# A ring of twelve 2 MB weight slots instead of eleven in a two-layer mixer and expert kernel

### What is the reference?

```python
for layer in range(2):
    i = layer // 2
    if layer % 2 == 0:   # latent attention beside forgetting attention
        x = x + even_mixer(rmsnorm(x, ln_mix_e[i]), w_in_e[i], ln_q_e[i], w_uq_e[i],
                           ln_kv_e[i], w_ukv_e[i], b_f_e[i], w_out_e[i])
    else:                # retention: 4 heads, q and k of 256, v and gate of 512
        x = x + odd_mixer(rmsnorm(x, ln_mix_o[i]), w_in_o[i], w_out_o[i])
    x = x + hier_moe(rmsnorm(x, ln_ffn[layer]), w_rg[layer], b_rg[layer], w_re[layer],
                     b_re[layer], w_gate[layer], w_up[layer], w_down[layer])
return rmsnorm(x, ln_f)
...
# in hier_moe: best group of 4, then the two best of its 8 experts; every expert e of the 32:
hid = jax.nn.silu(xb @ w_gate[e]) * (xb @ w_up[e])   # 1024 -> 512
return hid @ w_down[e]                               # 512 -> 1024
```

### What does the change do?

The ring gets a twelfth slot, 16 KB in each partition. The room comes from GpSimd's scratch for its own transfers, now set to 1024 bytes, and from the area of temporaries, 4696 floats before and 4416 now. The table of which unit goes to which slot is new for both expert stages and for the retention mixer, whose temporaries move with it. The first expert unit of layer 0 is issued straight after the masks, ahead of the output projection's weights, without a wait; in the retention mixer four expert units instead of three follow the first loads.

```diff
-RING = 11
+RING = 12
...
         AT_A = RING * UNIT
-        NA = 4696
+        NA = 4416
...
-        ring = at(0, "ring", [P, RING, UNIT])
+        ring = [at(s * UNIT, f"ring{s}", [P, UNIT]) for s in range(RING)]
...
-        sT = at(AT_A + 4096, "sT", [P, 384])
-        odd = at(9 * UNIT, "odd_consts", [P, NODD])
-        gain_o = at(9 * UNIT + 2048, "gain_final", [P, D])
-        raw = at(9 * UNIT, "residual_turned", [P, DC, SEQ])
-        vr = at(9 * UNIT + 3072, "vr", [P, TC, RV])
-        sq_odd = at(10 * UNIT, "squares_odd", [P, 4, 2 * SEQ])
-        sg = at(10 * UNIT, "sg", [P, TC, RV])
-        yr = at(10 * UNIT + 1024, "yr", [P, TC, RV])
-        yh = at(10 * UNIT + 2048, "y_high", [P, 4, SEQ], F32R)
-        yl = at(10 * UNIT + 3072, "y_low", [P, 4, SEQ], F32R)
+        sT = at(2 * UNIT + 2048, "sT", [P, 384])
+        odd = at(2 * UNIT, "odd_consts", [P, NODD])
+        gain_o = at(10 * UNIT, "gain_final", [P, D])
+        raw = at(2 * UNIT, "residual_turned", [P, DC, SEQ])
+        vr = at(2 * UNIT + 3072, "vr", [P, TC, RV])
+        sq_odd = at(4 * UNIT, "squares_odd", [P, 4, 2 * SEQ])
+        sg = at(4 * UNIT, "sg", [P, TC, RV])
+        yr = at(4 * UNIT + 1024, "yr", [P, TC, RV])
+        yh = at(4 * UNIT + 2048, "y_high", [P, 4, SEQ], F32R)
+        yl = at(4 * UNIT + 3072, "y_low", [P, 4, SEQ], F32R)
...
-        y_last = at(AT_A + 4160, "y_last", [P, SEQ])
-        g_last = at(AT_A + 4416, "g_last", [P, SEQ])
+        y_last = at(AT_A + 3904, "y_last", [P, SEQ])
+        g_last = at(AT_A + 4160, "g_last", [P, SEQ])
...
-        ODD_RAW, ODD_HIGH = (6, 4, 2, 8), (3, 5)
+        ODD_RAW, ODD_HIGH = (11, 8, 3, 5), (0, 9)
 
         def odd_parts(j):
             return ODD_HIGH[j % 2], ODD_RAW[j % 4]
...
-        MOE_SLOTS = ((2, 8, 3, 5, 10, 1, 7, 0, 9, 6, 4), (1, 7, 0, 6, 4, 2, 3, 10, 8, 5, 9))
+        MOE_SLOTS = ((11, 2, 8, 3, 5, 10, 1, 7, 0, 9, 6, 4), (10, 1, 7, 6, 11, 8, 3, 0, 4, 5, 9, 2))
...
             sp.dma_start(masks[:, :], consts[:, NFIXED:]).then_inc(masks_in, 16)
-            wo = w_out_e[0].rearrange("(u c p) n -> u p c n", u=2, c=4)
-            sp.wait_ge(pe_s, PE.at("Z1"))
-            sp.dma_start(tall(EVEN_SLOT[6]), wo[1]).then_inc(even_here[6], 16)
-            sp.wait_ge(pe_s, PE.at("QF1"))
-            sp.dma_start(tall(EVEN_SLOT[5]), wo[0]).then_inc(even_here[5], 16)
-
...
+            load_expert_part(0, 0)
+            wo = w_out_e[0].rearrange("(u c p) n -> u p c n", u=2, c=4)
+            sp.wait_ge(pe_s, PE.at("Z1"))
+            sp.dma_start(tall(EVEN_SLOT[6]), wo[1]).then_inc(even_here[6], 16)
+            sp.wait_ge(pe_s, PE.at("QF1"))
+            sp.dma_start(tall(EVEN_SLOT[5]), wo[0]).then_inc(even_here[5], 16)
             left_at = ("KF1", "S7", "VF1", "VF1", "O3", "U0", "U0", "OUT0:3", "O7", "OUT0:3", "OUT0:3")
-            for u in (0, 2, 3, 1, 4, 5, 6, 8, 7, 9, 10):
-                sp.wait_ge(pe_s, PE.at(left_at[u]))
+            for u in (1, 3, 4, 2, 5, 6, 7, 9, 8, 10, 11):
+                sp.wait_ge(pe_s, PE.at(left_at[u - 1]))
                 load_expert_part(0, u)
             n0 = rest_of_experts(0)
...
                 load_odd(j)
                 if j == 0:
-                    moe0_left(9)
+                    moe0_left(2)
                     sp.dma_start(odd[:, :], consts_odd).then_inc(odd_in, 16)
-            for u in range(3):
+            for u in range(4):
                 moe0_left(moe_slot(1, u))
                 load_expert_part(1, u)
             for j in range(4, ODD_UNITS):
 
                 sp.wait_ge(odd_used, 2 + j - 3)
                 load_odd(j)
-            for u, used in zip(range(3, RING - 1), (13, 14, 15, 15, 15, 16, 16)):
+            for u, used in zip(range(4, RING - 1), (13, 14, 15, 15, 15, 16, 16)):
 
                 sp.wait_ge(odd_used, 2 + used)
                 load_expert_part(1, u)
             sp.wait_ge(pe_s, PE.at("raw"))
             load_expert_part(1, RING - 1)
             n1 = rest_of_experts(1)
-            sp.wait_ge(moe_used[1], n1 * MOE_UNITS + unit_used(last_unit(1, 9)))
+            sp.wait_ge(moe_used[1], n1 * MOE_UNITS + unit_used(last_unit(1, 10)))
...
-    nc = _bacc.Bacc("TRN2", target_bir_lowering=False, num_devices=1)
+    nc = _bacc.Bacc("TRN2", target_bir_lowering=False, num_devices=1, dynamic_dma_scratch_size=1024)
```

More of the change, by code:

```diff
@@ L272, in build @@
         row_r, row_r2 = rt[:, 8:10], rt[:, 10:12]
-        spare = Cut(ring[:, 8, 0:2048])
+        spare = Cut(ring[8][:, 0:2048])
         zc = spare(TC * ZC, "p (c n) -> p c n", c=TC)
@@ L388, in wide @@
         def wide(s):
-            return ring[:, s, :].rearrange("p (c n) -> p c n", c=DC)
+            return ring[s].rearrange("p (c n) -> p c n", c=DC)
         def tall(s):
-            return ring[:, s, :].rearrange("p (c n) -> p c n", c=4)
-        z_w = ring[:, 0, 0:DC * ZC].rearrange("p (c n) -> p c n", c=DC)
+            return ring[s].rearrange("p (c n) -> p c n", c=4)
+        z_w = ring[0][:, 0:DC * ZC].rearrange("p (c n) -> p c n", c=DC)
         EVEN_SPLIT = (1, 2, 3, 5, 6)
@@ L413, in shaped @@
             return t[:, 0:n].rearrange("p (c n) -> p c n", c=c)
-        uq_w = ring[:, 10, 0:2 * HEADS * QK].rearrange("p (c n) -> p c n", c=2)
-        ukv_w = ring[:, 10, 2 * HEADS * QK:2 * HEADS * QK + 1024]
-        MOE_SLOTS = ((2, 8, 3, 5, 10, 1, 7, 0, 9, 6, 4), (1, 7, 0, 6, 4, 2, 3, 10, 8, 5, 9))
+        uq_w = ring[10][:, 0:2 * HEADS * QK].rearrange("p (c n) -> p c n", c=2)
+        ukv_w = ring[10][:, 2 * HEADS * QK:2 * HEADS * QK + 1024]
+        MOE_SLOTS = ((11, 2, 8, 3, 5, 10, 1, 7, 0, 9, 6, 4), (10, 1, 7, 6, 11, 8, 3, 0, 4, 5, 9, 2))
         MOE_UNITS = GROUPS * BODY_UNITS
@@ L497, in load_expert_part @@
                 if u < MOE_UNITS - 1:
-                    sp.dma_start(ring[:, s, :], v).then_inc(moe_here[l][s], 16)
+                    sp.dma_start(ring[s], v).then_inc(moe_here[l][s], 16)
                 else:
-                    sp.dma_start(ring[:, s, 0:UNIT // 2], v[:, 0:UNIT // 2]).then_inc(moe_here[l][s], 16)
-                    sp.dma_start(ring[:, s, UNIT // 2:], v[:, UNIT // 2:]).then_inc(M[l]["last_half_here"], 16)
+                    sp.dma_start(ring[s][:, 0:UNIT // 2], v[:, 0:UNIT // 2]).then_inc(moe_here[l][s], 16)
+                    sp.dma_start(ring[s][:, UNIT // 2:], v[:, UNIT // 2:]).then_inc(M[l]["last_half_here"], 16)
             def rest_of_experts(l):
@@ L534, in load_odd @@
                 elif j:
-                    sp.dma_start(ring[:, s, :], units_o["qk v g".split().index(kind) * RH + h]).then_inc(odd_here[s], 16)
+                    sp.dma_start(ring[s], units_o["qk v g".split().index(kind) * RH + h]).then_inc(odd_here[s], 16)
                 else:
@@ L538, in load_odd @@
                         quarter = slice(n * UNIT // 4, (n + 1) * UNIT // 4)
-                        sp.dma_start(ring[:, s, quarter], units_o[0][:, quarter]).then_inc(first_here[n], 16)
+                        sp.dma_start(ring[s][:, quarter], units_o[0][:, quarter]).then_inc(first_here[n], 16)
             def moe0_left(slot):
@@ L1315, in high @@
                     cols = slice(i * n // pieces, (i + 1) * n // pieces)
-                    nc.scalar.activation(part[h_slot][:, cols], ring[:, u_slot, cols], ACT.Copy).then_inc(done, 1)
+                    nc.scalar.activation(part[h_slot][:, cols], ring[u_slot][:, cols], ACT.Copy).then_inc(done, 1)
             def even_high_of(u, pieces=2, which=None):
@@ L1642, in low @@
                     highs(i)
-                    tt(part[u_slot][:, cols], ring[:, u_slot, cols], part[h_slot][:, cols].bitcast(F32), ALU.subtract
+                    tt(part[u_slot][:, cols], ring[u_slot][:, cols], part[h_slot][:, cols].bitcast(F32), ALU.subtract
                        ).then_inc(done, 1)
```

### Where does the old version spend its time?

The page is one execution under the profiler, slowest core; times in us unless marked ns, Lnnn a source line. Parts: engine busy times, 40 slices in busy tenths (PEclk is TensorE's granted clock), DMA queues, the critical chain, the costliest instruction groups (busy, mean ns, idle before and its releaser), DMA issues.

```text
span 1246.2 us, 29232 instructions
## 1 busy us (share of the span) xinstructions
PE 945.1 (76%) x13270; PEld 739.7 (59%) x13270; DVE 333.7 (27%) x713; ACT 278.5 (22%) x545; POOL 45.5 (4%) x68
## 2 busy tenths in 40 slices
PE   9999878656566665768999999968757666757665
PEld 6878756535354544546798888846535443535443
DVE  3666312101110111113764554312111111111112
ACT  5654411000000000003644445401100000000002
POOL 1043100000000000000100000100000000000000
PEclk9999889979796989879999999889988797879877
DMA  9456899999999999999853534999999999999995
GB/s 336 170 201 272 323 428 425 426 426 425 427 426 428 425 426 425 427 426 423 368 207 135 203 135 169 405 428 425 424 428 425 427 426 427 427 426 426 426 427 222
DMA packets 40381, 456.45 MB, mean 366 GB/s; under 512 B 4784, under 2 KB 5952, under 8 KB 13888
## 3 DMA queue, kind: packets, MB, share of 16 engines
q1 hardware_dynamic: 40032, 454.01, 87.6%
q0 software_dynamic: 224, 0.55, 0.2%
HBM read 453.50 MB, written 1.05 MB: 365 GB/s over the span
## 4 chain that ended last, share of the span: by engine, by line
DMA 44%; PE 44%; another core or an unknown queue 4%; DVE 3%; issue 2%; ACT 1%; POOL 1%; SPq 0%; DVEq 0%; PEldq 0%; ACTq 0%; POOLq 0%
DMA ring<-in_w_down 21%; DMA ring<-in_w_gate 12%; PE wk L1097 9%; DMA ring<-in_w_up 8%; PE wk L1130 5%; PE wk L655 3%; PE wk L659 3%; PE wk L658 3%; PE wk L1081 3%; DMA ring<-in_units_o 2%; PE total L655 2%; PE total L659 2%; PE total L658 2%; PE total L1025 1%
## 5 line engine op out<-in xcount | busy, mean ns | idle before, releaser
L1097 PE MATMUL wk<-ring,xg 128*32 128x128 f32 x8192 | 296.4, 306 | 158.5 <-DMA ring<-in_w_up 83.3
L1097 PEld LDWEIGHTS wk<-ring,xg 128*32 128x32 f32 x8192 | 255.6, 123 | 208.8 <-DMA ring<-in_w_up 95.1
L1130 PE MATMUL wk<-ring,hidT 128*32 128x256 f32 x2048 | 160.5, 466 | 115.1 <-DMA ring<-in_w_down 88.1
L1130 PEld LDWEIGHTS wk<-ring,hidT 128*32 128x32 f32 x2048 | 72.6, 129 | 186.4 <-issue 165.1
L1892 DVE TENSOR_TENSOR hid<-wk,act_g 128x128 f32<-128x128 f32 x64 | 24.0, 375 | 420.4 <-ACT act_g L1468 420.4
L1468 ACT ACTIVATE act_g<-wk 128x128 f32<-128x128 f32 x64 | 17.7, 277 | 447.9 <-PE wk L1097 447.9
L1482 ACT ACTIVATE ye<-wk 32x256 f32<-32x256 f32 x124 | 46.2, 373 | 284.8 <-PE wk L1130 284.1
L1906 DVE COPY ye<-wk 32x256 f32<-32x256 f32 x124 | 52.6, 424 | 209.9 <-PE wk L1130 209.1
L1643 DVE TENSOR_TENSOR slot_parts<-ring,slot_parts 128x1024 fp32r<-128x1024 f32 (+1 forms) x82 | 98.2, 1246 | 26.4 <-ACT slot_parts L1316 26.2
L1316 ACT ACTIVATE slot_parts<-ring 128x1024 fp32r<-128x1024 f32 (+1 forms) x82 | 83.0, 1070 | 36.2 <-PE wk L655 18.7
L1081 PEld LDWEIGHTS wk<-sel,scaled_rows 128*128 128x128 f32 x512 | 60.3, 196 | 11.7 <-issue 9.4
(11 more groups left out here) (306 smaller groups left out, 1168.9 us busy)
## 6 DMA issues: line engine op xcount, KB each, us to landing
ring<-in_w_gate SPq DMA_DIRECT2D x64, 2048.0 KB, 49.0
ring<-in_w_up SPq DMA_DIRECT2D x64, 2048.0 KB, 49.8
ring<-in_w_down SPq DMA_DIRECT2D x62, 2048.0 KB, 48.7
ring<-in_units_o SPq DMA_DIRECT2D x11, 2048.0 KB, 8.2
ring<-in_w_out_o SPq DMA_DIRECT2D x4, 2048.0 KB, 7.7
ring<-in_w_in_e SPq DMA_DIRECT2D x3, 2048.0 KB, 17.7
ring<-in_w_out_e SPq DMA_DIRECT2D x2, 2048.0 KB, 12.4
ring<-in_w_down SPq DMA_DIRECT2D x4, 1024.0 KB, 47.4
```

What stands on the lines that cost most here:

```text
L1097: last = nc.tensor.matmul(wk[0][32 * j:32 * j + 32, part * P:(part + 1) * P], xe[:, k, :], w_[:, k, j * P:(j + 1) * P], start=(k == 0), st ...
L1130: last = nc.tensor.matmul(wk[3][32 * j:32 * j + 32, 0:256], hidT[:, k, :], wd[:, k, j * 256:(j + 1) * 256], start=(k == 0), stop=(k == 3))
```

### What were the times without the change?

| | before |
|---|---|
| timed runs, us | 1245.12, 1245.72, 1246.91 |
| span of the profiled execution, us | 1246.2 |
| TensorE (PE) busy, us | 945.1 (76%) |
| VectorE (DVE) busy, us | 333.7 (27%) |
| ScalarE (ACT) busy, us | 278.5 (22%) |
| GpSimd (POOL) busy, us | 45.5 (4%) |
| moved by DMA | 456.45 MB, mean 366 GB/s |
| chain that ended last | DMA 44%, PE 44% |
| mean granted TensorE clock | 0.899 of full speed |

### What did the forecast say?

DMA was taken to bound both expert stages and TensorE the mixers. Two early units of 4.92 us gave 1245.7 - 9.8 = 1235.9 us; the prediction was 1236.0 us, range 1233.5 to 1240.5.

### Did it help?

Faster: a run takes 0.87% less time than it did.

The kernel after takes 1234.34 us, the median of four runs (1233.35 to 1236.42), against 1245.78 us: a ratio of 0.9913, 95% interval 0.9901 to 0.9924. That is 11.4 us less; 9.7 were forecast, and the time lies in the range.

What follows compares the result with a forecast made beforehand.

Steps and rivals of the forecast that it cites:

- bytes moved ahead of time: In each of the two mixers, one more 2048 KB unit lands in idle DMA time: 4.92 us each, 9.8 us together.
- the other slots: In the retention mixer, new slots for high parts are left by the last expert units before the first retention unit lands.
- The order of the queue: Early units go ahead of other loads in both mixers, delaying them up to 4.92 us; up to 2 us loss allowed.
- loads delayed by the fourth expert unit: Retention mixer: the first later load comes up to 4.92 us later; most later ones have slack.
- The way to a slower kernel: Retention mixer: three heads' weights late, 4.92 us each, 14.8 us lost against 9.8 gained, about 1250.7 us; slower chance 0.04.
- the output projection's weights, behind the early unit: Even mixer: these weights land up to 4.92 us later; the DMA has gaps there, so nothing was counted.
- GpSimd's scratch of 1024 bytes: GpSimd's few small loads may come a little later with less scratch, without a reader that waits; no size given.
- The sum: Whole kernel: two units of 4.92 us give 9.8 us, all on the path that sets the end: 1235.9 us.

### Why was the prediction right, and where it was short?

**The main cause is bytes moved ahead of time.** An expert stage ends soon after its last weights have landed. In each mixer the twelfth slot lets one more 2 MB unit land while the DMA has idle time, so that each stage has one unit less to wait for. At the 426 GB/s of the full stage a unit is 2.097 MB / 426 GB/s = 4.92 us, two are 9.8 us. With twelve slots kept but neither mixer taking the extra unit, the kernel took 1243.63 us instead of 1234.34: 9.3 of the 11.4 us hang on the two early loads alone. Undone one at a time they cost 6.1 us (even mixer) and 3.8 us (retention mixer), together 9.9. The traces put the gain where it was forecast: the first expert stage took 451.9 us before and 447.2 after, the second one, up to its last expert, 450.7 and 445.5, together 9.9 us less. Without the even mixer's early unit the first of them took 451.9 and 452.1 us in two kernels, with it 446.8 and 447.2. So the prediction was right in its mechanism, and not by luck.

A ring that merely is deeper inside the expert stages does not explain the gain: it shortens no transfer, and the DMA was full there but for the dip told below. With both early loads undone the kernel was still 2.5 us faster than the kernel before (1246.1 us in the 13 runs taken beside it; interval 1.9 to 4.2); this is what the twelfth slot, the other slots and the smaller scratch give together, and the forecast had put it at nothing. No run takes them apart.

The Trainium skill's page "DMA: Bandwidth & Descriptors" (section "Where 436 GB/s comes from") puts the ceiling of the paths into on-chip memory at 435 GB/s, and this trace agrees with 426 GB/s at a share of 1.01. The same section has about 358 GB/s bind for loads from HBM; this case's expert stages ran at 426 GB/s for over 300 us, so here that limit did not bind.

**The order of the queue was harmless, as forecast.** The prediction allowed up to 2 us for loads delayed by the fourth expert unit. The first load behind that unit landed 28.8 us after its issue instead of 24.7, ScalarE waited 1.4 us for it, and TensorE stayed busy for 123.45 of 124 us. The way to a slower kernel that the prediction named, the weights of three heads late by a unit each, did not come about: the mixer took 176.6 us after and 177.6 before. In the even mixer the output projection's weights, behind the early unit, took 16.8 us to land (median of two) instead of 12.4, and nothing waited visibly: in both traces the first token gathering matmul of the expert stage starts at 144.5 us. With that start unchanged GpSimd's scratch of 1024 bytes shows no cost either.

**Beside the two units there may be about 1.6 us of further gain.** The sum took everything but the two units as unchanged. The interval of the measured gain is 9.5 to 12.3 us, so the sum's 9.8 lies within it, and a missing term is shown only by the 2.5 us that are left with both early loads undone. Three small items are in the traces:

- The retention mixer, from its first rotation to its last output projection matmul, took 177.6 us before and 176.6 us after, and 176.6 us in all three experiments, which have twelve slots and new places too. Its 512-column matmuls are shorter. The page's groups (busy us, mean ns) before:

```profile
L659 PE MATMUL wk<-slot_parts,x_low 128*128 128x512 f32 x128 | 50.5, 394 | 0.0
```

  and after:

```profile
L659 PE MATMUL wk<-slot_parts,x_low 128*128 128x512 f32 x128 | 49.9, 390 | 0.0
```

  Why they are shorter at the same granted clock of 1.00 is open; no run changed the slots alone.
- The last expert's first 64 matmuls took 2.72 us before and 1.95 us after: 0.8 us at the very end, where TensorE's time counts again. The rows before and after, then the first 1.9 us of each as rows by stretch, with the granted clock third from the right (0.79 and 1.00):

```profile
1224.67 2.72 PE L1097 MATMUL wk<-ring,xg 128*32 128x128 f32 x64 [2.89 <-DMA ring<-in_w_gate]
1213.81 1.95 PE L1097 MATMUL wk<-ring,xg 128*32 128x128 f32 x64 [1.20 <-DMA ring<-in_w_gate]
1224.60:1226.50 1.90, 1.83 (x52) 1.83 (x56) 0.00 (x0) 0.00 (x0) 0.00 (x0) 0.79 0.62 259
1213.80:1215.70 1.90, 1.89 (x70) 1.89 (x74) 0.00 (x0) 0.00 (x0) 0.00 (x0) 1.00 0.64 263
```

  TensorE had stood idle for 2.89 us before and for 1.20 us after. With the even mixer's unit undone it was 2.28 us idle and 2.78 us of matmuls, with the retention mixer's undone 1.78 us and 3.23 us, with both undone 1.37 us and 1.96 us. Of the four kernels with twelve slots two were fast here and two slow, so the number of slots does not decide it; that it hangs on when the last units happen to land is argued, from one trace each.
- A dip of the DMA, when the units queued at the mixer's end have landed and the next slots are only just free, cost 1.6 us before and 1.3 us after: 8 us at 342 and 358 GB/s instead of 426. With the retention mixer's extra unit queued only at the mixer's end it was gone (430 GB/s, and 424 with both early loads undone).

They add up to 1.0 + 0.8 + 0.3 = 2.1 us, against 1.6 us between the forecast sum and the measured gain; the last two are read from one trace of either kernel, and the timed runs of the kernel after spread over 3 us, so the split of these is argued, not shown.

The dip also suggests why undoing the two units did not cost the same. A unit withheld from the retention mixer and queued where the DMA is about to run dry costs 4.9 us less the 1.3 us that it fills; the second expert stage, up to its last expert, took 448.3 and 447.8 us in the two kernels without the early unit, 445.5 and 444.6 in the two with it, about 3 us. The unit of the even mixer had no such refill: its stage lost 4.7 to 5.3 us without it. The 6.1 and 3.8 us of the timed runs are 2.3 us apart, with a spread of about 2.5 us within each kernel, so they support this no more than weakly.

### What carries over to other kernels?

Where a stage waits for weights at the full rate of the DMA, a further buffer is worth what it lets land during the idle DMA time ahead of that stage: bytes divided by the stage's own rate, once for each such gap. Check that the slot is really free in the gap and that the load is issued there, since the depth alone gives little once the DMA is full (here 2.5 us at most, against 9.3 for the early loads). To measure it, keep the buffer and only delay the load: that tells early bytes from everything else that came with the room.

### What was not expected of the hardware?

A load that is alone in the queue takes longer to land than its bytes take to move. In the retention mixer, where units come one at a time, a unit of 2048 KB took a median of 8.2 us from issue to landing before and 8.8 us after, against 4.92 us for each when many are queued. The page's line before:

```profile
ring<-in_units_o SPq DMA_DIRECT2D x11, 2048.0 KB, 8.2
```

The rate is not the reason. A unit of the output projection was issued alone at 647.11 us in the kernel before and had landed 7.5 us later; by stretches (columns as above):

```profile
648.00:649.00 1.00, 1.00 (x6) 0.78 (x5) 0.74 (x1) 1.00 (x2) 0.00 (x0) 1.00 0.68 90
649.00:654.00 5.00, 5.00 (x23) 4.05 (x22) 3.90 (x4) 2.77 (x4) 0.00 (x0) 1.00 0.99 398
```

Up to 648 us nothing moved, and the 5 us from 649 us carried 1.99 of its 2.097 MB at 398 GB/s. What a lone load adds is mostly its start, some 1.9 us here. The dip fits this: of its 8 us before, one us fell to 246 GB/s and the next to 131, right after the next load had been issued, at 805.82 us. By this estimate, for a stage that is short of work in the queue, a few loads issued together are worth more than the same loads one by one; no run here tried it.
